# A hybrid encoder step: order of the turned rows ahead of the key projection, and values' products of a head from high and low halves

## The diff under test

Two things are changed. First, around the turns of `x1`: TensorE takes the products of tile 0 with units 0 and 1 ahead of the turn of tile 2, and those of tile 1 ahead of the turn of tile 3, where it had turned tile 2 first and then taken both tiles. VectorE and ScalarE lists are reordered to go with it: the low halves of tile 0 come ahead of `normalised(2)` and `residual(3)`, the first units' halves ahead of `out_row(0, 3, 4)`. Second, the products of the values with the weights of the prompt's first three key blocks are made as three products of `fp32r` halves, in place of one of plain float32. VectorE makes the halves `VH` and `VL` of the value rows and the low half `WTL` of the turned weights; `WTH` takes the place of `WT` in memory. The fourth key block and the sample rows stay as they were.

```diff
@@ tensors
+        AT = FA_AT + 4 * (EARLY + 2 * MEMW)
+        VH = nc.alloc_sbuf_tensor_at("VH", [P, 3, P], F32R, offset=AT)
+        VL = nc.alloc_sbuf_tensor_at("VL", [P, 3, P], F32R, offset=AT + 12 * P)
+        WTL = nc.alloc_sbuf_tensor_at("WTL", [P, 9 * P], F32R, offset=AT + 24 * P)
+        WTH = nc.alloc_sbuf_tensor_at("WTH", [P, 3, 512], F32R, offset=FA_AT + 4 * (39 * P + 2 * TOK + 2 * P + 12 * 512))
+        LOW_AT = (0, 4 * P, 7 * P)
@@ TensorE, values
-                pe.matmul(PS[:, 7, :], VR[:, 0, :], WT[:, 0, :], start=True, stop=False, **kw)
-                pe.matmul(PS[:, 7, P:], VR[:, 1, :], WT[:, 1, 0:3 * P], start=False, stop=False, **kw)
-                pe.matmul(PS[:, 7, 2 * P:], VR[:, 2, :], WT[:, 2, 0:2 * P], start=False, stop=False, **kw)
+                for kb in range(3):
+                    n = 512 - kb * P
+                    vh, vl = VH[:, kb, :], VL[:, kb, :]
+                    wh, wl = WTH[:, kb, 0:n], WTL[:, LOW_AT[kb]:LOW_AT[kb] + n]
+                    pe.matmul(PS[:, 7, kb * P:], vh, wh, start=(kb == 0), stop=False, **kw)
+                    pe.matmul(PS[:, 7, kb * P:], vh, wl, start=False, stop=False, **kw)
+                    pe.matmul(PS[:, 7, kb * P:], vl, wh, start=False, stop=False, **kw)
@@ ScalarE, copy_weights
-                act.activation(WT[:, 2, 0:3 * P], PS[:, 6, 0:3 * P], ACT.Copy)
+                act.activation(WTH[:, 2, 0:2 * P], PS[:, 6, 0:2 * P], ACT.Copy)
+                act.activation(WT[:, 2, 2 * P:3 * P], PS[:, 6, 2 * P:3 * P], ACT.Copy)
@@ VectorE, copy_weights
+                dve.wait_ge(s_vr, h * 48 + 48)
+                mine(dve.tensor_copy(VH[:], VR[:, 0:3, :]))
+                mine.wait()
+                dve.tensor_tensor(VL[:], VR[:, 0:3, :], VH[:].bitcast(F32), ALU.subtract)
                 dve.wait_ge(s_wt, h + 1)
-                dve.tensor_copy(WT[:, 0, :], PS[:, 4, :])
-                dve.tensor_copy(WT[:, 1, :], PS[:, 5, :]).then_inc(s_wte, 1)
+                mine(dve.tensor_copy(WTH[:, 0, :], PS[:, 4, :]))
+                mine(dve.tensor_copy(WTH[:, 1, 0:3 * P], PS[:, 5, 0:3 * P]))
+                dve.tensor_copy(WT[:, 1, 3 * P:], PS[:, 5, 3 * P:])
+                mine.wait()
+                dve.tensor_tensor(WTL[:, 0:4 * P], PS[:, 4, :], WTH[:, 0, :].bitcast(F32), ALU.subtract)
+                dve.tensor_tensor(WTL[:, 4 * P:7 * P], PS[:, 5, 0:3 * P], WTH[:, 1, 0:3 * P].bitcast(F32), ALU.subtract)
+                dve.wait_ge(s_wte, h * 2 + 1)
+                dve.tensor_tensor(WTL[:, 7 * P:9 * P], PS[:, 6, 0:2 * P], WTH[:, 2, 0:2 * P].bitcast(F32), ALU.subtract).then_inc(s_wte, 1)
@@ TensorE, after layer 0's output projection
             last_chunk(phases["out_a"], x1_between)
-            turn_x1(pe, 2)
...
-            for tiles in ((0, 1), (2,), (3,)):
-                for k in range(2 if 0 in tiles else 3):
-                    kv_unit(k, tiles)
-                if 0 in tiles:
-                    turn_x1(pe, 3)
-                if 2 in tiles:
-                    kv_unit(2, (0, 1))
+            for t in range(2):
+                for k in range(2):
+                    kv_unit(k, (t,))
+                turn_x1(pe, t + 2)
+            for k in range(3):
+                kv_unit(k, (2,))
+            kv_unit(2, (0, 1))
+            for k in range(3):
+                kv_unit(k, (3,))
             turn_x1(pe, NT - 1)
@@ ScalarE
             turned_high(act, 7)
+            next_unit(0)
+            out_square(0, 3, 4)
+            next_unit(1)
+            turned_high(act, 8)
             x1_squared(3)
-            out_square(0, 3, 4)
-            next_unit(0)
-            turned_high(act, 8)
-            next_unit(1)
             turned_high(act, 9)
@@ VectorE
             out_row(0, 3, 0)
+            out_row(0, 3, 1)
             residual(0, 0)
-            out_row(0, 3, 1)
             residual(0, 1)
+            out_row(0, 3, 2)
             normalised(0)
-            out_row(0, 3, 2)
             residual(0, 2)
             normalised(1)
             out_row(0, 3, 3)
+            turned_low(dve, 7)
+            normalised(2)
             residual(0, 3)
-            normalised(2)
-            turned_low(dve, 7)
+            next_unit(0)
+            next_unit(1)
+            turned_low(dve, 8)
             out_row(0, 3, 4)
-            next_unit(0)
-            turned_low(dve, 8)
-            next_unit(1)
             normalised(3)
             turned_low(dve, 9)
```

More of the change, by code:

```diff
@@ L48 @@
 WL_AT = 114816
+FA_AT = 137536
 EARLY = 16768
@@ L2192, in _ @@
             with dve.Fori(0, BATCHES) as i:
-                mine.enter(i, 10)
+                mine.enter(i, 16)
                 for r in range(2):
```

## The program it belongs to

```python
x1 = x + rms_norm(out, g_post)                    # end of layer 0
kv = rms_norm(x1, g_kv) @ w_kv                    # 2048 x 3072; k, v = halves
# layer 1, for each of 12 heads:
z = einsum('bqhd,bkhd->bhqk', q, k) * scale
log_keep = where(causal, log_sigmoid(-z), 0)
later = cumsum(log_keep, axis=3, reverse=True) - log_keep
w = where(causal, exp(log_sigmoid(z) + later), 0)
o = einsum('bhqk,bkhd->bqhd', w, v)               # values' products
```

## The kernel as it stood

| | before |
|---|---|
| time, median of 3 runs | 2217.78 us (2217.68 to 2220.92) |
| time of the profiled execution | 2218.32 us |
| its span in the trace | 2216.6 us |
| TensorE busy | 2181.2 us (98%) |
| VectorE busy | 1103.6 us (50%) |
| ScalarE busy | 877.4 us (40%) |
| GpSimd busy | 321.3 us (14%) |
| TensorE granted clock, mean | 0.996 |

### One profiled run, no edit

The page is one execution under the profiler, slowest core; times in us unless marked ns, Lnnn a source line. Parts: engine busy times, 40 slices in busy tenths (PEclk is TensorE's granted clock), DMA queues, the critical chain, the costliest instruction groups (busy, mean ns, idle before and its releaser), DMA issues.

```text
span 2216.6 us, 33417 instructions
## 1 busy us (share of the span) xinstructions
PE 2181.2 (98%) x12452; PEld 1855.1 (84%) x12452; DVE 1103.6 (50%) x1874; ACT 877.4 (40%) x1665; POOL 321.3 (14%) x476
## 2 busy tenths in 40 slices
PE   8999999999999999999999999999999999999998
PEld 7788888888888998887888888888888888988887
DVE  5658889888745453224522222345444444653223
ACT  5543332333455352223322222456565654542221
POOL 1621202211101000002100000122121312010000
PEclk9999999999999999999999999999999999999999
DMA  7723434434644334223333333444444445554224
GB/s 271 242 79 110 113 107 110 124 101 117 235 131 147 110 106 176 76 76 114 140 103 100 115 99 100 145 148 134 135 140 141 130 136 180 166 162 171 76 76 152
DMA packets 177398, 293.38 MB, mean 132 GB/s; under 512 B 25476, under 2 KB 105008, under 8 KB 174000
## 3 DMA queue, kind: packets, MB, share of 16 engines
q1 hardware_dynamic: 133872, 164.57, 24.5%
q0 software_dynamic: 24448, 87.68, 12.8%
q10 hardware_dynamic: 19008, 40.18, 5.3%
HBM read 243.09 MB, written 48.61 MB: 132 GB/s over the span
## 4 chain that ended last, share of the span: by engine, by line
PE 80%; DVE 12%; issue 3%; ACT 2%; DMA 2%; POOL 1%; DVEq 0%; ACTq 0%; SPq 0%; POOLq 0%
PE PS L1501 11%; PE PS L1503 11%; PE PS L1502 11%; PE PS L208 10%; PE PS L209 10%; PE PS L210 10%; DVE WL L190 2%; PE PS L1463 2%; PE PS L1465 2%; PE PS L1464 2%; PE PS L822 1%; DVE FA L653 1%; DVE FA L649 1%; DVE FA L644 1%; DVE FA L646 1%
## 5 line engine op out<-in xcount | busy, mean ns | idle before, releaser
L190 DVE SCALAR_TENSOR_TENSOR WL<-RAW,vec,WH 128x256 fp32r<-128x256 f32 (+1 forms) x608 | 281.2, 522 | 488.3 <-ACT WH L176 483.8
L208 PE MATMUL PS<-XH,WH 128*128 128x512 f32 (+1 forms) x1408 | 522.4, 371 | 1.2 <-DVE EST L2224 1.2
L209 PE MATMUL PS<-XL,WH 128*128 128x512 f32 (+1 forms) x1408 | 511.1, 363 | 0.0
L210 PE MATMUL PS<-XH,WL 128*128 128x512 f32 (+1 forms) x1408 | 510.4, 362 | 0.0
L1501 PE MATMUL PS<-WH,XH 128*128 128x512 f32 x1168 | 456.6, 391 | 4.5 <-DVE WL L185 3.4
L1502 PE MATMUL PS<-WL,XH 128*128 128x512 f32 x1168 | 455.1, 390 | 0.0
L1503 PE MATMUL PS<-WH,XL 128*128 128x512 f32 x1168 | 455.1, 390 | 0.0
L176 ACT ACTIVATE WH<-RAW,vec 128x256 fp32r<-128x256 f32 (+1 forms) x608 | 281.6, 533 | 334.9 <-DMA RAW<-in_w_kv_dram 167.1
L185 DVE TENSOR_TENSOR WL<-RAW,WH 128x1024 fp32r<-128x1024 f32 (+1 forms) x120 | 144.0, 1206 | 322.8 <-ACT WH L172 322.5
L210 PEld LDWEIGHTS PS<-XH,WL 128*128 128x128 f32 x1408 | 264.4, 188 | 38.0
L208 PEld LDWEIGHTS PS<-XH,WH 128*128 128x128 f32 x1408 | 264.9, 188 | 35.2 <-issue 1.8
(11 more groups left out here) (315 smaller groups left out, 2309.0 us busy)
## 6 DMA issues: line engine op xcount, KB each, us to landing
RAW<-in_w_in_a_dram SPq DMA_DIRECT2D x64, 512.0 KB, 4.3
RAW<-in_w_in_b_dram SPq DMA_DIRECT2D x64, 512.0 KB, 3.8
RAW<-in_w_kv_dram SPq DMA_DIRECT2D x48, 512.0 KB, 3.8
RAW<-in_w_out_a_dram SPq DMA_DIRECT2D x32, 512.0 KB, 3.7
RAW<-in_w_out_b_dram SPq DMA_DIRECT2D x32, 512.0 KB, 3.8
scratch_in_a<-EST ACTq DMA_DIRECT2D x32, 320.0 KB, 4.0
RAW<-in_w_glu_dram SPq DMA_DIRECT2D x24, 384.0 KB, 3.3
scratch_in_b<-EST ACTq DMA_DIRECT2D x26, 320.0 KB, 3.5
```

What stands on the lines that cost most here:

```text
L190: ins = eng.scalar_tensor_tensor(out=wview(WL, slot, ph)[:, kt, :], in0=wview(RAW, slot, ph)[:, kt, :], scalar=vec[:, g:g + 1], in1=wview( ...
L208: pe.matmul(acc, wh, xh, start=first, stop=False)
L209: pe.matmul(acc, wh, xl, start=False, stop=False)
L210: return pe.matmul(acc, wl, xh, start=False, stop=last)
```

## A guess before measuring

The prediction took TensorE to bound both places, at 98% of the span. It summed 6.0 us at the turns and 4.4 in the values' products to 10.4 us of 2217.8, giving 2207.4 us, range 2203.5 to 2212.5.

## Measured

New time over old: 0.998, so close to no change.

The changed kernel takes 2214.64 us (median of 14 runs), the kernel before 2218.93 us (median of 14 runs, those of the table above among them). The ratio is 0.998, with a 95% interval from 0.9972 to 0.9988: 2.7 to 6.2 us less, some 4.3 us. The prediction had 2207.4 us and a range from 2203.5 to 2212.5: the direction is right, the gain is less than half of the 10.4 us that were forecast. The profiled execution took 2213.36 us, with a span of 2211.7 us.

A forecast was written before the change was run, and what follows sets the result against it.

The forecast's parts named there:

- The values' products: Values' products of three key blocks: halves take 1.57 us against 1.94, VectorE ready 0.4 us early; 12 heads save 4.4 us.
- The turns: Turns of x1: tile 0's low halves first let tile 1's turn start at once; 6 of 8.4 us come back.
- the 8.4 us: Loss claimed at the turns before the change: a 4.03 us wait, then two turns taking 7.7 us where one takes 1.7.
- The other side: Slower case: VectorE ends late, heads net +3 us; turns' wait only moves, costing some 3 us; 2224 us, slower 0.05.
- almost nowhere but at the turns: TensorE over the whole kernel: busy 98% of the span, claimed to wait almost nowhere except at the turns.

## Afterwards

### Why the prediction was right in direction and less than half of the size

The forecast was 10.4 us less: 6.0 at the turns and 4.4 in the values' products. Measured were 4.3 (2.7 to 6.2). The main cause of the measured outcome: the change is worth what the values' products give, about 4 us, and the new order at the turns gives nothing that can be measured. With the values' products in halves alone the kernel had a ratio of 0.9986 (0.9976 to 0.9995) and took 438.0 us over the twelve heads against 442.3; with the order at the turns alone it had 0.9997 (0.9987 to 1.0007), between 2.9 us faster and 1.6 us slower.

**The values' products: right.** The step was that nine products of halves take 1.57 us where three plain ones took 1.94, that VectorE's longer list ends 0.4 us ahead of need, and that twelve heads give 4.4 us. Measured: 1.59 us, 0.74 us ahead of need, 4.2 us. It held because the prices were start-to-start distances in the same kernel, 0.23 us for 512 columns and 0.12 for 256, with 384 put between them at 0.17 (measured 0.18). VectorE's list is 2,176 columns, not the 2,300 of the prediction, and took 2.75 us and not 3. The plain product of 512 columns stood 0.86 us to the next. For the halves the Trainium skill, "TensorE: Matmul & The Clock Gate", section "Wait — 56ns, not 53.3ns?", states N ÷ 2.4 GHz and about 2.5 ns more between matmuls at the full clock; by that an estimate for 512 columns is 0.216 us. The trace has 0.23, and the measurement decides.

**The turns: the failed step.** It was that 8.4 us are lost at the turns, that the wait moves to unit 0's low half and shrinks to 2 us, and that 6 us come back. The wait did move to unit 0 and was 2.07 us, as forecast. But in place of 6 us the stretch from the start of tile 0's turn to the start of tile 4's gave back 1.45 (37.77 to 36.32) between the two traces, and the new order alone nothing that the times show. TensorE's waits in that stretch fell only from 4.76 us (4.03 and 0.73) to 4.35 (2.07, 1.93 and 0.35). The mistake was to take the first wait behind the old one for the last. Three things were not seen.

First, the 8.4 us were not all a wait that a new order can take away. In the kernel before, two turns of 3.65 us ran at a granted clock of 0.50, 1.2 GHz in place of 2.4, after TensorE had stood idle 4.03 us. By the rows, a turn takes 1.7 us at full clock. With the old order and the values' part alone, the clock recovered sooner and the stretch took 35.99 us in place of 37.77. So 1.8 us of the profiled loss were one execution's clock. The Trainium skill, same page, section "What's actually happening", states that the clock has two levels and that the lower one is the state without activity; by that rule the trace agrees, with 1.00 and 0.50 the levels seen in this stretch and a fall only behind idle time.

Second, unit 1's weights were late. In the kernel before, ScalarE came to unit 1's high half only at 1056.58 and did not wait for them:

```profile
1056.58 1.32 ACT L176 ACTIVATE WH<-RAW,vec 128x512 fp32r<-128x512 f32 x2
```

With the new order TensorE took unit 0 alone, 1.4 us of work, and then waited for unit 1: ScalarE had stood 3.30 us for the weights, and began their half only at 1052.55. The first four loads of weights land 7.6 us after their issue (median), while `x1` rows are stored by the same DMA engines (busy share 1.04 and 1.08). With two stores issued later they land in 5.0 us, ScalarE starts unit 1's half 2.6 us sooner (2.2 us counted from the start of tile 0's turn) and the stretch falls from 36.3 to 34.1 us; the times alone (a ratio of 0.9975 against 0.998) do not show that gain. With unit 0's low half put ahead of the residual of tile 3 on VectorE's list, and the stores as they were, the wait only went from unit 0 (2.07 to 0.96 us) to unit 1 (1.93 to 3.24 us), at 36.2 us. On the DMA engines, the Trainium skill, "DMA: Bandwidth & Descriptors", section "Rules for kernel authors", states that DMAs issued from different engines run on the same 16 DMA engines and interleave; the runs agree, as the loads come from SyncE's queue and the stores from GpSimd's.

Third, a load behind the second wait. The change moved the squares of tile 3 on ScalarE behind the halves of unit 1 and of tile 1. GpSimd takes the root of tile 3 from those squares, and only then issues the load of tile 4's input rows: at 1058.60 us, where the kernel before had it at 1052.64:

```profile
1052.64 0.61 POOL L2321 DMA_DIRECT2D FA<-in_x_sample_dram  x1
```

VectorE needs the rows for the residual of tile 4, and makes unit 2's low half behind it, for which TensorE waits. With the load issued ahead of that root, on top of the later stores, the stretch fell to 32.7 us, 3.6 us below the whole change. That is near the 31.8 us of the prediction (37.8 less 6), but by two edits that it did not have. The ratio to the kernel before was then 0.9956 (0.9939 to 0.9973).

The second and the third are one path. In the five kernels with the new order in which that load comes behind the root of tile 3, the residual of tile 4 starts 6.0 to 6.2 us after the load's issue, and TensorE starts unit 2's products 15.8 to 15.9 us after ScalarE begins unit 1's high half. That half begins 12.1 to 12.5 us after the start of tile 0's turn in the four with the early stores, and their stretches are 36.2 to 36.7 us; with the stores later it begins 9.9 us after, 2.2 us sooner, and the stretch is 2.2 us shorter. So the arrival of unit 1's weights sets the stretch, through ScalarE, GpSimd and VectorE, and not through TensorE's own wait for unit 1.

**The clock that cost nothing.** In the whole change the granted clock was at 0.50 for some 6 us. With TensorE's two waits filled by 18 turns of the identity each it stayed at 1.00, and with the order at the turns alone it also stayed up; but both have stretches as long, 36.4 and 36.7 us, as the wait for unit 2 was then 2.43 us in place of 0.35. The path above, on which TensorE's products do not lie, is the limit there, so what the clock gives back ahead of it is waited away.

**The other side.** The way named for a slower kernel, that each head waits for VectorE, did not come: no wait stands ahead of any head's products. The other half of it, that the wait at the turns only moves and gives nothing back, did come by the times, but without the 3 us that it was to cost. And TensorE did not wait almost nowhere but at the turns, as the prediction has it: of some 26 us of waits in the trace before, 4.8 are there. That enters neither sum.

What stays open: 1.3 us given back behind the heads in the profile after, of which 0.7 us are a longer wait in layer 1's memory attention (2.0 against 1.3 us). With the values' part alone that wait was 1.0 us, with the order at the turns alone 1.3, with the stores later 2.0, and with the whole change and TensorE's waits at the turns filled 1.0, so it goes with no part of the change that was tried apart.

### What to carry to other kernels

A change of shape of a product (plain float32 to three products of halves) was priced here to a tenth of a microsecond a head from start-to-start distances in the same trace, where the engine that makes the halves had idle time just ahead. A wait that is taken away by a new order gives back only the distance to the next limit: before counting it, follow each input of the next few steps back through every engine's list, DMA included, and see when it would be ready. Where the profile shows a long operation next to a wait, read the granted clock there before counting its length as loss.

### What the runs showed of the hardware

Waits of the same length did not always bring the clock down: gaps of 2.06 and 2.48 us left it at 1.00 (order at the turns alone), gaps of 2.07 and 1.93 us did not (whole change). It also came back sooner in one execution than in another after the same wait of about 4 us, by 1056 in one and by 1062 in the other. Where TensorE itself was the limit, one profile of such a stretch differed from another by 1.8 us for that reason (37.77 and 35.99 us with the old order). Where the late weights were the limit it did not matter: 36.3 us with some 6 us at 0.50, 36.4 and 36.7 us with none.
